# MLP up tiles in pairs of seven block products, interleaved with half-contraction down tiles

### What is the reference?

```python
D_MODEL, SEQ, DEPTH = 1024, 512, 2
D_FF = 4 * D_MODEL
for l in range(DEPTH):
    ...
    x = x + jnp.einsum('bse,ed->bsd', mix, w_out[l]).astype(x.dtype)
    h = rmsnorm(x, mlp_norm[l])
    u = jnp.square(jax.nn.relu(jnp.einsum('bsd,df->bsf', h, w_up[l])))
    x = x + jnp.einsum('bsf,fd->bsd', u, w_down[l]).astype(x.dtype)
return rmsnorm(x, final_norm)
```

### What does the change do?

Of a layer's 32 up tiles 6 stay plain. The other 26 are taken as 13 pairs. A pair is a 2 x 2 block product (two halves of the contraction, two of the tokens, two tiles of weights), computed by seven block products in place of eight: A, B, T, U, S, V, D, each 4 chunks x 3 matmuls of 256 columns. S, T, U and D take mixed activations, formed once a layer, and S, T, U and V take sums of weight blocks, which VectorE forms for every pair (SA to SD) before ScalarE and GpSimd split them. Products accumulate in PSUM over each other; ScalarE copies a running sum out three times in a pair (VA, VB, VC), and VectorE joins it to another (CA, CB, CD). Down tiles contract 4 hidden chunks (an eighth) in place of 8, so there are 62 to a layer in place of 32, two of them of full contraction at the end; four of them stand between the products of each pair. Weight slots grow to six and raw buffers to four. The loops over quarters become straight code.

The order of a pair (`P*` products, `DF` down tile, `DE` its addition, `K*` splits, `V*` copies and relu, `C*` joins, `UH`/`UL` split of hidden chunks, `L*` loads):

```diff
+MLP_PAIR = '''
+KPk1 LDk3 PAp0 VAp0 KAp1 KDp1 SAp1 SBp1 PBp0 CAp0 KBp1 DFd0 DEd0 SCp1 SDp1 LUp2 PTp0 VBp0 KTp1 PUp0 KUp1 DFd1 DEd1 KPk2 LDk4
+PSp0 VCp0 CBp0 KSp1 DFd2 DEd2 PVp0 VDp0 CCp0 KVp1 PDp0 UHu0 CDp0 ULu0 UHu1 ULu1 DFd3 DEd3
+'''
+BEFORE_END = words(MLP_OPEN) + [s for g in range(FIRST_PAIR, 15) for s in words(MLP_PAIR, g)] + words(MLP_LAST_PAIR, 15)
```

TensorE:

```diff
+            def up_product(bank, weights_, part, start):
+                for c in range(HC):
+                    pe.matmul(bank, weights_[:, c], part(0, c), start=start and c == 0, stop=False, skip_group_check=not start)
+                    pe.matmul(bank, weights_[:, c], part(1, c), start=False, stop=False, skip_group_check=not start)
+                    mm = pe.matmul(bank, weights_[:, HC + c], part(0, c), start=False, stop=c == HC - 1,
+                                   skip_group_check=not start)
+                mm.then_inc(p_done, 1)
...
-                quarter(0, True)
...
+                    elif step in UP_KINDS:
+                        kind, pair = step[1], pair_index(l, n)
+                        pe.wait_ge(w_ready, split_count(l, "K" + kind, n))
...
+                        elif kind == "T":
+                            pe.wait_ge(snapped, 3 * pair + 1)
+                            up_product(acc_a[n % 2], granule("T", n), lambda h, c: mixed(1, h, c), False)
...
+                        elif kind == "S":
+                            pe.wait_ge(snapped, 3 * pair + 2)
+                            up_product(acc_a[n % 2], granule("S", n), lambda h, c: mixed(0, h, c), False)
+                        elif kind == "V":
+                            pe.wait_ge(snapped, 3 * pair + 3)
+                            up_product(acc_a[n % 2], granule("V", n), lambda h, c: xm[:, h, HC + c, HALF:], False)
+                        else:
+                            pe.wait_ge(joined, 3 * pair + 2)
+                            up_product(acc_d[n % 2], granule("D", n), lambda h, c: mixed(3, h, c), False)
+                    elif step == "DF":
...
+                        down_waits(l, n)
+                        down_products(l, n, down_bank[n], lambda b, c: u[:, b, c], ready if opens else None).then_inc(tile_done, 1)
```

ScalarE, GpSimd and VectorE, the parts that run in every pair:

```diff
+            def split_up(l, kind, g):
...
+                act.activation(granule(kind, g)[:, 0:HC], granule_from(kind), ACT.Identity).then_inc(w_hi, 1)
+            def snapshot(l, step, g):
...
+                act.activation(dst[g % 2], acc_a[g % 2], ACT.Identity).then_inc(snapped, 1)
...
+                pool.tensor_tensor(to[:, HC:], granule_from(kind), to[:, 0:HC].bitcast(F32), ALU.subtract).then_inc(w_ready, 1)
...
+            def weight_sum(l, which, g):
...
+                dve.tensor_tensor(wsum[:, dst], a, b, op).then_inc(wsum_ready, 1)
+                dve.drain()
...
+                    elif step == "CA":
+                        dve.tensor_tensor(kf[:, 0, 0:HALF], acc_b, saved_a[n % 2], ALU.add).then_inc(joined, 1)
+                    elif step == "CC":
+                        dve.scalar_tensor_tensor(kf[:, 0], kf[:, 0], 0.0, kf[:, 0], ALU.max, ALU.mult).then_inc(mlp_sq, 1)
```

### Where does the old version spend its time?

How to read it: one execution, slowest core, us unless ns; L and a number is a source line. 1 busy time by engine, 2 the same in 40 slices (tenths; PEclk the granted TensorE clock), 3 DMA queues, 4 the chain that set the end, 5 groups by cost and what they waited for, 6 DMA issues and landing times.

```text
span 1186.0 us, 15497 instructions
## 1 busy us (share of the span) xinstructions
PE 1154.9 (97%) x5546; PEld 969.2 (82%) x5546; DVE 538.6 (45%) x783; ACT 590.7 (50%) x942; POOL 574.1 (48%) x310
## 2 busy tenths in 40 slices
PE   7999998999999999999999999899999999999996
PEld 5789887878888888888888889787888888888886
DVE  6766678654222222223355666758522222222224
ACT  5789898544133233134346888965422422322442
POOL 3454754664444444444744564456444444444452
PEclk9999999999999999999999999999999999999998
DMA  5220211223222323223222121012233232232222
GB/s 188 72 71 19 90 36 36 95 84 107 94 96 97 105 88 106 88 89 100 95 72 73 52 72 52 20 54 90 89 107 107 89 106 90 88 106 88 101 77 72
DMA packets 30027, 99.65 MB, mean 84 GB/s; under 512 B 3600, under 2 KB 5648, under 8 KB 29968
## 3 DMA queue, kind: packets, MB, share of 16 engines
q1 hardware_dynamic: 28992, 97.80, 24.6%
q10 hardware_dynamic: 976, 1.08, 0.3%
HBM read 96.77 MB, written 2.10 MB: 83 GB/s over the span
## 4 chain that ended last, share of the span: by engine, by line
PE 86%; ACT 7%; DVE 3%; issue 2%; ACTq 1%; DVEq 1%; DMA 0%
PE DW L441 24%; PE DW L443 23%; PE DW L442 23%; PE Z L441 2%; PE Z L443 2%; PE Z L442 2%; PE DW L528 2%; PE Z L594 1%; PE O L607 1%; PE Z L577 1%; ACTq L813 1%; ACT xm L786 1%; ACT work L814 1%; PE O L552 1%; ACT probs L853 1%
## 5 line engine op out<-in xcount | busy, mean ns | idle before, releaser
L955 POOL TENSOR_TENSOR w<-raw,w 128x1024 fp32r<-128x1024 f32 x178 | 429.1, 2413 | 410.4 <-ACT w L701 405.0
L701 ACT ACTIVATE w<-raw 128x1024 fp32r<-128x1024 f32 x177 | 185.7, 1051 | 226.8 <-PE DW L443 213.1
L441 PE MATMUL DW<-xm,w 128*128 128x512 f32 x512 | 200.2, 391 | 1.5 <-issue 1.5
L441 PE MATMUL DW<-stage,w 128*128 128x512 f32 x512 | 199.4, 389 | 0.6 <-DVE stage L1271 0.6
L443 PE MATMUL DW<-xm,w 128*128 128x512 f32 x512 | 199.2, 389 | 0.0
L442 PE MATMUL DW<-xm,w 128*128 128x512 f32 x512 | 199.2, 389 | 0.0
L443 PE MATMUL DW<-stage,w 128*128 128x512 f32 x512 | 199.2, 389 | 0.0
L442 PE MATMUL DW<-stage,w 128*128 128x512 f32 x512 | 199.2, 389 | 0.0
L1312 DVE TENSOR_TENSOR DW<-DW,probs 128x512 f32<-128x512 f32 x62 | 43.4, 700 | 224.5 <-PE DW L443 224.5
L1296 DVE TENSOR_TENSOR kf<-o 128x512 f32<-128x512 f32 x64 | 52.1, 814 | 204.0 <-ACT o L890 203.9
L441 PE MATMUL DW<-xa,w 128*128 128x512 f32 x296 | 119.1, 403 | 9.7 <-DVE xa L1073 7.6
(11 more groups left out here) (226 smaller groups left out, 1666.2 us busy)
## 6 DMA issues: line engine op xcount, KB each, us to landing
raw<-in_weights SPq DMA_DIRECT2D x179, 512.0 KB, 3.3
x<-in_x SPq DMA_DIRECT2D x6, 256.0 KB, 5.7
out_x<-x SPq DMA_DIRECT2D x6, 256.0 KB, 2.5
raw<-in_weights SPq DMA_DIRECT2D x2, 256.0 KB, 4.4
x<-in_x ACTq DMA_DIRECT2D x2, 256.0 KB, 5.0
out_x<-x ACTq DMA_DIRECT2D x2, 256.0 KB, 2.5
work<-in_positions SPq DMA_DIRECT2D x1, 256.0 KB, 6.7
gains<-in_gains ACTq DMA_DIRECT2D x1, 28.0 KB, 3.8
```

What stands on the lines that cost most here:

```text
L441: pe.matmul(bank, w[:, slot, 0, k], rhs[:, 0, c], start=start, stop=False)
L701: act.activation(w[:, slot_of(l * PACKS + p), 0], raw[:, p % 2], ACT.Identity).then_inc(w_hi, 1)
L955: pool.tensor_tensor(w[:, slot, 1], raw[:, p % 2], w[:, slot, 0].bitcast(F32), ALU.subtract).then_inc(w_ready, 1)
```

### How long did it take before?

| what | value |
|---|---|
| time, median of 3 runs | 1188.52 us (1188.2 to 1190.65) |
| span of the profiled execution | 1186.0 us; its own time is one of such runs and is not listed apart |
| granted TensorE clock, mean | 0.994 |
| TensorE matmul busy | 1154.9 us, 97% |
| GpSimd busy | 574.1 us, 48% |
| ScalarE busy | 590.7 us, 50% |
| VectorE busy | 538.6 us, 45% |
| chain that ended last | PE 86%, ACT 7%, DVE 3% |
| DMA | 99.65 MB, 84 GB/s in the mean |

### Did it help?

Run time went up by 0.67%.

The kernel became slower: 1197.2 us (median of 4 runs, 1196.49 to 1197.48) against 1188.36 us of the kernel before on the same chip (1187.62 to 1190.65); ratio 1.0067, 95% interval 1.0055 to 1.0079. The profiled execution spans 1195.7 us against 1186.0 us. The forecast was 1168.7 us.

A forecast was written before the change was run, and what follows sets the result against it. TensorE was taken to bound the kernel in the MLP, where the change acts. From 1188.5 us, 20.8 saved by 26 pairs and 1 added for seams gave 1168.7 us, range 1164 to 1180.

The forecast's parts named there:

- The opening: Head of each layer's MLP: six plain tiles, over 30 us, give time to prepare the mixed activations.
- The gain of the pairs: MLP up tiles: a pair takes 10.08 us in place of 10.88, 0.80 us less; 26 pairs give 20.8 us.
- No waits in the steady loop: MLP pair loop: other work lies between each product and the read-out it waits for, so no wait expected.
- GpSimd's splits of half packs: Pair loop: seven half packs at an estimated 1.2 us each, some 13 us of GpSimd in a pair of about 21.
- The strongest way to a slower kernel: Pair loop: splits, snapshots and joins delay TensorE 1.6 us a pair, 41.6 us against 20.8 saved, 1209 us; slower: chance 0.08.
- all seams: Seams of both layers' MLPs: 1 us allowed in total.

The follow-up runs named there:

- the second order: Changed kernel, opening reordered: last plain tile's square and first down additions ahead of the fourth chunk's mixing and two weight sums; 1189.96 us, 1.0010 of the kernel before.

### Why was the prediction wrong?

**The main cause.** The seven block products need sums and differences of activations (the mixing), which are formed at the head of each layer's MLP, on VectorE with splits on ScalarE between. In the order of the change they are not done in the time that TensorE's products there take. The opening of a layer, from its first plain up tile to its first block product, takes 54.4 and 54.8 us in place of 44.6 and 44.5 us for the same products before, and the first pair of tiles, with its four down tiles, 25.5 and 25.4 us in place of the 21.04 us of every later pair. With the mixing left out and everything else as it was the kernel took 1174.2 us, 23 us less than the 1197.2 us with it, and 14 us less than before the change (1187.95 us on the same chip).

**The gain of the pairs: right, 0.08 us too large.** A gain of 0.80 us was forecast for a pair, from 84 products of half the columns at 0.120 us against 48 at 0.227 us. A pair with its down tiles takes 21.04 us against 21.76 us of the same work before, 0.72 us less; 26 pairs give 18.7 us, not 20.8.

**No waits in the steady loop: right.** Pair follows pair every 21.04 us from the second to the last of each layer. GpSimd's splits of half packs took 1.43 to 1.58 us where 1.2 us was estimated, so that it was busy for 67.2 of 90 us in the loop, some 15.7 us a pair and not 13; VectorE, whose added work the prediction did not count, was busy for 68.9 of the 90 us. Neither reached TensorE. The strongest way to a slower kernel that was named, a wait of 1.6 us in each pair, did not come about: the kernel became slower in another way.

**The opening: wrong, and this is the step that failed.** The prediction gave the six plain tiles "over 30 us, to prepare the mixed activations" and allowed 1 us for all seams. It counted the time that TensorE offers, and not what VectorE has to do in it. In the first layer's opening VectorE was busy for 42.7 us and waited 8.7 us for ScalarE between its steps, together more than the 44.6 us that the same products took before; with the mixing left out it was busy for 29.1 us. One by one its operations there last 45.5 us, the end of the last lying behind the opening; some 12.8 us of this are above the shortest duration of the same operations, held by GpSimd, which splits weights at that time. Unheld they would be 32.7 us, so it is the sum of work, holding and waits, and not the work alone, that is too long. With GpSimd's splits of whole packs made in two halves, which leaves ScalarE's work as it is, the kernel took 1192.8 us, 4.4 us less. The seams, the places where one kind of tile follows another, cost 30.5 us, not 1: 20.0 us in the two openings, 8.9 us in the first pairs, 1.6 us at the first layer's end.

**How lateness reaches TensorE: by the fixed order of every engine.** ScalarE stood still for 5.0 us before the split of a mixed chunk, while the relu of a finished plain tile stood behind it; that tile's PSUM bank and the weights of a later plain tile came late by it. Two other orders of the same instructions took 1193.4 and 1190.0 us: the waits of the plain tiles went, and one wait came up ahead of the first pair or inside it, 15.0 and 11.5 us in both layers together. Order is worth 7 us of the 23 at least; in the second order a copy that TensorE waited for still stood 3.1 us behind splits that it did not need, so a better one should give more. The second order and GpSimd's splits in halves together took 1186.95 us, 0.2% less than the kernel before. How much of the 23 us no order can give back was not settled.

**Not the weights.** If the loads and splits of the opening came late by themselves, long waits would have been left without the mixing: 3.4 us in the first pairs and 1.6 us at the first layer's end were left. They, and the gain of 18.7 us in place of 20.8, account for that kernel, at 1174.2 us, staying above the forecast of 1168.7 us.

### What carries over to other kernels?

If a scheme that saves products in a loop needs a preparation ahead of the loop, cost that too: sum the preparing engine's operations over that stretch, those that it had before included, at the durations that they have beside the other engines, add its waits for them, and hold the sum against the stretch, as one does for the loop. Here 18.7 us were gained in the loop and 30.5 us lost around its head. Where each engine works in a fixed order, put what TensorE waits for next ahead of what it needs only later, on every engine: a wait taken away in one place comes up in the next as long as the engine behind it has too much to do, as it did here (19.7 us of waits went and 15.0 us came).

### What did the runs show of the hardware?

VectorE operations with both operands in SBUF waited for a running GpSimd instruction to its end. The squares of the plain tiles' hidden chunks took 0.69, 1.59 and 2.51 us (shortest, median, longest): the two that met no GpSimd instruction took 0.69 us, and each of the other ten ended 0.55 us behind the GpSimd instruction that it had met. The additions with one operand in PSUM never took more than 0.694 us, though 97 of the 122 overlapped a GpSimd instruction. The two groups in the kernel after, by line (count: shortest/median/longest ns, first and last start):

```profile
L1656 DVE TENSOR_TENSOR kf<-kf x12: 692/1588/2511, 250.8 to 882.5; 128x512 f32<-128x512 f32 x12
```

```profile
L1690 DVE TENSOR_TENSOR x<-DW,x x122: 691/692/694, 292.6 to 1173.2; 128x512 f32<-128x512 f32 x122
```

With GpSimd's splits of whole packs cut in half, the longest of a chunk's four sums and differences of activations fell from 2.63 to 1.52 us, and that edit alone made the kernel 4.4 us faster (1192.8 us). The Trainium skill, page "SBUF — State Buffer", section "Who interferes with whom", says that a VectorE instruction with two SBUF inputs contends with a GpSimd instruction that reads SBUF, because the two engines share a pair of ports under an exclusive lock, and that one with at most one SBUF input (outside the modes that use two ports) does not contend; this case's trace agrees on both, with the numbers above. The kernel before had squares of the same size and hardly felt it: 8 of 64 met a GpSimd instruction, all 8 were held, and the median stayed 0.69 us. Nor does holding cost where VectorE has time: with the mixing left out the six squares of an opening took 11.9 and 12.8 us together, against 10.4 us with it, and TensorE waited nowhere in the opening.

Half a clock can follow a short wait: after TensorE had waited 3.3 us in the second layer's opening the granted clock was 0.50 for the 3 us that followed, and a down tile took 4.40 us in place of 2.91. In the first layer the same wait was followed by none. With the opening in another order, where TensorE waited 6.9 and 8.1 us in one piece, the granted clock was 0.50 for 6.8 and 10.2 us. So a wait of 3.3 us cost 1.5 us more than its length in one layer and nothing more in the other.
